# Experts in groups of four, each with a fixed pass of 128 more rows, in a two-layer transformer with a mixture of experts

**Profile.** One profiled execution on the slowest core, in us unless ns is written; L12 is line 12 of the kernel. 1 busy time (PEld: TensorE's weight loads), 2 busy tenths in 40 slices (PEclk: granted clock), 3 DMA queues, 4 the chain that ended last, 5 costly groups with the idle time before them and its releaser, 6 DMA issues.

```text
span 2119.3 us, 25838 instructions
## 1 busy us (share of the span) xinstructions
PE 1947.5 (92%) x8890; PEld 1358.8 (64%) x8891; DVE 1280.3 (60%) x2046; ACT 753.5 (36%) x1282; POOL 784.6 (37%) x1237
## 2 busy tenths in 40 slices
PE   7998899999999998988999999799999897987875
PEld 5873467888887884466888888567665476332332
DVE  7567667678745547467668854789937774111113
ACT  4256724334322346643334432312144631110010
POOL 0325766676401004766667610165612011111100
PEclk9999999999999999999999999999999997999998
DMA  4210122233224211122333232233222154899984
GB/s 161 90 63 24 58 90 101 108 109 119 92 96 143 95 58 41 56 81 83 109 119 109 91 105 102 104 109 126 101 79 80 70 209 188 353 423 422 424 372 180
DMA packets 44698, 293.71 MB, mean 139 GB/s; under 512 B 8188, under 2 KB 8444, under 8 KB 21424
## 3 DMA queue, kind: packets, MB, share of 16 engines
q1 hardware_dynamic: 32544, 253.30, 31.6%
q0 software_dynamic: 11040, 27.46, 3.5%
q10 hardware_dynamic: 1008, 11.53, 1.3%
HBM read 279.50 MB, written 25.17 MB: 144 GB/s over the span
## 4 chain that ended last, share of the span: by engine, by line
PE 77%; DVE 9%; DMA 7%; ACT 3%; issue 2%; POOL 0%; SPq 0%; ACTq 0%; DVEq 0%; POOLq 0%
PE bank L893 11%; PE bank L895 11%; PE bank L894 11%; DMA experts<-in_experts 6%; PE bank L1382 4%; PE bank L1106 3%; PE bank L1108 3%; PE bank L1107 3%; PE bank L1028 2%; PE bank L1042 2%; PE bank L1411 2%; PE bank L1137 2%; PE bank L1138 2%; PE bank L1139 2%; PE bank L1003 1%
## 5 line engine op out<-in xcount | busy, mean ns | idle before, releaser
L893 PE MATMUL bank<-h_high,w_high 128*128 128x512 f32 x1040 | 409.2, 393 | 17.1 <-ACT h_high L1749 12.5
L894 PE MATMUL bank<-h_low,w_high 128*128 128x512 f32 x1040 | 406.4, 391 | 0.0
L895 PE MATMUL bank<-h_high,w_low 128*128 128x512 f32 x1040 | 406.4, 391 | 0.0
L1637 ACT ACTIVATE w_high<-extra 128x2048 fp32r<-128x2048 f32 (+2 forms) x97 | 169.7, 1750 | 285.4 <-DVE w_low L2144 285.3
L2141 DVE TENSOR_SCALAR extra<-ring 128x2048 int32<-128x2048 int32 (+2 forms) x97 | 111.9, 1153 | 210.8 <-PE bank L895 114.9
L893 PEld LDWEIGHTS bank<-h_high,w_high 128*128 128x128 f32 x1040 | 196.4, 189 | 64.6 <-ACT w_high L1637 14.1
L894 PEld LDWEIGHTS bank<-h_low,w_high 128*128 128x128 f32 x1040 | 196.3, 189 | 41.1 <-issue 0.7
L895 PEld LDWEIGHTS bank<-h_high,w_low 128*128 128x128 f32 x1040 | 196.2, 189 | 41.3
L2144 DVE TENSOR_TENSOR w_low<-ring,extra 128x2048 fp32r<-128x2048 f32 (+2 forms) x97 | 204.7, 2111 | 3.3
L1382 PE MATMUL bank<-experts,rstd 128*64 128x512 f32 x496 | 142.7, 659 | 29.7 <-DMA experts<-in_experts 22.1
L1382 PEld LDWEIGHTS bank<-experts,rstd 128*64 128x64 f32 x496 | 46.3, 151 | 122.7 <-issue 121.6
(11 more groups left out here) (546 smaller groups left out, 4244.5 us busy)
## 6 DMA issues: line engine op xcount, KB each, us to landing
experts<-in_experts SPq DMA_DIRECT2D x29, 2048.0 KB, 31.1
ring<-in_w_ffn_in SPq DMA_DIRECT2D x44, 1024.0 KB, 4.8
experts<-in_experts SPq DMA_DIRECT2D x30, 1024.0 KB, 28.0
ring<-in_w_ffn_out SPq DMA_DIRECT2D x32, 704.0 KB, 4.0
ring<-in_w_feature SPq DMA_DIRECT2D x14, 1024.0 KB, 4.8
last_slot<-in_experts SPq DMA_DIRECT2D x5, 2048.0 KB, 30.7
ring<-in_w_rest SPq DMA_DIRECT2D x9, 1024.0 KB, 4.9
ring<-in_w_out SPq DMA_DIRECT2D x8, 1024.0 KB, 4.8
```

What stands on the lines that cost most here:

```text
L893: pe.matmul(dst, high[:, at], h_high[:, k, :], start=p == 0, stop=False)
L894: pe.matmul(dst, high[:, at], h_low[:, k, :], start=False, stop=False)
L895: return pe.matmul(dst, low[:, at], h_high[:, k, :], start=False, stop=p == KD - 1)
L1637: act.activation(w_high[par_][:, lo:words], w_part[par_][:, lo:words], ACT.Copy).then_inc(w_split, 1)
```

**Timings so far.**

| | us |
|---|---|
| median of 3 runs | 2121.64 (2119.43 to 2122.24) |
| span of the profiled execution | 2119.3 |
| PE busy | 1947.5 (92%) |
| DVE busy | 1280.3 (60%) |
| PE bank L1382 (gate and up of the fixed passes, one tile of the slots) busy | 142.7 |

**Computes.**

```python
def _hier_moe(x, w_rg, b_rg, w_re, b_re, w_gate, w_up, w_down):
    ...
    g_prob = jax.nn.softmax((xt @ w_rg).astype(f32) + b_rg.astype(f32), axis=-1)
    g_top, g_sel = lax.top_k(g_prob, 1)
    ...
    e_prob = jax.nn.softmax(e_in, axis=-1)
    e_top, e_idx = lax.top_k(e_prob, TOP_K)
    w = g_top * e_top / jnp.sum(e_top, axis=-1, keepdims=True)
    expert_id = g_sel * EXPERTS_PER_GROUP + e_idx
    combine = jnp.sum(jax.nn.one_hot(expert_id, N_EXPERTS, dtype=f32) * w[..., None], axis=1).astype(x.dtype)
    y = jnp.zeros_like(xt)
    for e in range(N_EXPERTS):
        h = jax.nn.silu(xt @ w_gate[e]) * (xt @ w_up[e])
        y = y + combine[:, e:e + 1] * (h @ w_down[e])
    return y.reshape(b, s, d)
```

**Patch.** Experts are taken four at a time, one of each group of experts, with at most 32 rows each: each fills a quarter of the columns of TensorE. Behind each of the first seven groups of four comes one fixed pass of 128 further rows of one of the four experts, whose weights are still in their slots; a register tells the slot. Further lists have 128 rows. Those that find no such pass are taken one by one in the loop, which loads the weights again and runs at least once. There are 15 fixed passes in place of 18, and the two kinds use two sets of tiles in turn. Loads are issued two experts at a time, each when its slot is free, which for the expert of the fixed pass is one pass later.

```diff
-ROWS = P // 2
-SPARE = 4
-STEPS = (NE + SPARE) // 2
-MAX_MORE = T * 2 // (ROWS + 1) - SPARE
-LISTS = 32
+ROWS = P // 4
+QUADS = NE // 4
+STEPS = 2 * QUADS - 1
+MAX_MORE = NE - 1
+LISTS = 48
 assert STEPS + MAX_MORE <= LISTS
 EXPERT_SLOTS = 5
 FIXED_SLOTS = EXPERT_SLOTS + 1
+EXPERT_AT = [p % 4 * QUADS + p // 4 for p in range(NE)]
...
-SHIFT_PAIR = 7
-SHIFT_ROWS = 6
-assert ROWS == 1 << SHIFT_ROWS and P == 1 << SHIFT_PAIR
+SHIFT_PASS = 7
+assert P == 1 << SHIFT_PASS
 BACK = (0, 1, 2, 3, 4, 7, 5, 6)
+
+
+def slot_word(e):
+
+    return (e + 1) % FIXED_SLOTS * EXPERT_WORDS
+
+
+def fixed(p):
+
+    return isinstance(p, int) and p < STEPS
+
+
+def pass_set(p):
+
+    return p % 2 if fixed(p) else 0
+
+
 OUT_NORM_TILES = [(3, 4), (4, 5), (5, 6), (6, 8), (0, 3)]
...
-        def loads_of(e):
-            slot = e % FIXED_SLOTS if e < NE else e % EXPERT_SLOTS
-            return slot, sum(f % FIXED_SLOTS == slot for f in range(min(e, NE))) + 1
-
         def expert_part(e, lo, n):
-            slot = e % FIXED_SLOTS if e < NE else e % EXPERT_SLOTS
-            return last_slot[:, lo:lo + n] if slot == EXPERT_SLOTS else experts[:, slot * EXPERT_WORDS + lo:slot * EXPERT_WORDS + lo + n]
-
-        xgt = rstd.rearrange("p c t -> p (c t)")
-        hh = cmix[0].rearrange("p (c d) -> p c d", c=2)
-        hgt = cmix[1][:, 0:2 * P]
+            at = slot_word(e) + lo
+            return all_slots[:, at:at + n]
+
+        xgt = [rstd.rearrange("p c t -> p (c t)"), tail[:, 0:2 * NQ * P]]
+        hh = [v.rearrange("p (c d) -> p c d", c=2) for v in (cmix[0][:], rt_tiles[0])]
+        hgt = [cmix[1][:, n * 2 * P:(n + 1) * 2 * P] for n in range(2)]
...
+            def load_gate(e):
+                sp.dma_start(expert_part(e, 0, KD * 2 * DE), a["experts"][e, :, 0:KD * 2 * DE]).then_inc(expert_in[e % FIXED_SLOTS], 16)
+
             def load_down(e):
-                slot = e % FIXED_SLOTS
-                sp.dma_start(expert_part(e, KD * 2 * DE, 2 * D), a["experts"][e, :, KD * 2 * DE:]).then_inc(expert_down_in[slot], 16)
-
-            def load_expert(e):
-                slot = e % FIXED_SLOTS
-                if e >= FIXED_SLOTS:
-                    sp.wait_ge(gated, (e - FIXED_SLOTS) // 2 + 1)
-                elif slot == EXPERT_SLOTS:
-                    sp.wait_ge(hrows_out, 16 * (NQ + 1))
-                sp.dma_start(expert_part(e, 0, KD * 2 * DE), a["experts"][e, :, 0:KD * 2 * DE]).then_inc(expert_in[slot], 16)
-                if e >= FIXED_SLOTS:
-                    sp.wait_ge(down_done, 2 * ((e - FIXED_SLOTS) // 2 + 1))
-                load_down(e)
+                sp.dma_start(expert_part(e, KD * 2 * DE, 2 * D), a["experts"][e, :, KD * 2 * DE:])\
+                  .then_inc(expert_down_in[e % FIXED_SLOTS], 16)
 
             sp.wait_ge(pe_done, done2("w_out2", KD - 1))
-            load_expert(EARLY_EXPERTS + 1)
+            sp.dma_start(plan, a["plan"]).then_inc(plan_in, 16)
+            load_gate(EARLY_EXPERTS + 1)
+            load_down(EARLY_EXPERTS + 1)
             sp.wait_ge(pe_done, done2("norm2", 2))
             load_down(EARLY_EXPERTS)
-            for e in range(EARLY_EXPERTS + 2, NE):
-                load_expert(e)
+            sp.wait_ge(hrows_out, 16 * (NQ + 1))
+            load_gate(EXPERT_SLOTS)
+            load_down(EXPERT_SLOTS)
             sp.wait_ge(planned, 1)
-            for n in range(SPARE):
-                e = sp.value_load(more_i[0:1, 0, n:n + 1], min_val=0, max_val=NE - 1)
-                slot = (NE + n) % EXPERT_SLOTS
-                before = max(f for f in range(NE) if f % FIXED_SLOTS == slot) // 2
-                sp.wait_ge(gated, before + 1)
-                sp.dma_start(expert_part(NE + n, 0, KD * 2 * DE), a["experts"][e, :, 0:KD * 2 * DE]).then_inc(expert_in[slot], 16)
-                sp.wait_ge(down_done, 2 * (before + 1))
-                sp.dma_start(expert_part(NE + n, KD * 2 * DE, 2 * D), a["experts"][e, :, KD * 2 * DE:]).then_inc(expert_down_in[slot], 16)
+            for e in range(FIXED_SLOTS, NE, 2):
+                free = [sp.value_load(more_i[0:1, 3, n:n + 1], min_val=1, max_val=STEPS)
+                        for n in EXPERT_AT[e - FIXED_SLOTS:e - FIXED_SLOTS + 2]]
+                for j in range(2):
+                    sp.wait_ge(gated, free[j])
+                    load_gate(e + j)
+                for j in range(2):
+                    sp.wait_ge(down_done, free[j] * 2)
+                    load_down(e + j)
+            sp.wait_ge(planned, 2)
             more = sp.value_load(steps_i[0:1, 0:1], min_val=0, max_val=MAX_MORE - 1) + 1
...
             def gate_up(p, at=None):
+                b, xt = bank[2 + pass_set(p)], xgt[pass_set(p)]
                 pe.wait_ge(x_turned, p * 2 + 2)
-                if not (isinstance(p, int) and p == 0):
+                if not fixed(p):
                     pe.wait_ge(hidden, p)
+                elif p >= 2:
+                    pe.wait_ge(hidden, p - 1)
                 if at is None:
-                    for e in (2 * p, 2 * p + 1):
-                        slot, loads = loads_of(e)
-                        pe.wait_ge(expert_in[slot], 16 * loads)
-                else:
+                    for e in range(2 * p, 2 * p + 4):
+                        pe.wait_ge(expert_in[e % FIXED_SLOTS], 16 * (e // FIXED_SLOTS + 1))
+                elif not fixed(p):
                     pe.wait_ge(more_in, p * 16 - 16 * (STEPS - 2))
-                    pe.wait_ge(planned, 1)
                 for k in range(KD):
                     if at is None:
-                        for s in range(2):
-                            ins = pe.matmul(bank[2][s * ROWS:(s + 1) * ROWS, :], xgt[:, k * P + s * ROWS:k * P + (s + 1) * ROWS],
+                        for s in range(4):
...
+                    ins = pe.transpose(bank[4][:, (2 * n + k) * P:(2 * n + k + 1) * P], hh[n][:, 1, k * P:(k + 1) * P], c("ident"))
                 ins.then_inc(h_turn_done, 1)
 
             def down(p, at=None):
+                ht_ = hgt[pass_set(p)]
                 pe.wait_ge(h_turned, p + 1)
                 if not (isinstance(p, int) and p == 0):
                     pe.wait_ge(y_evac, p * 2)
                 if at is None:
-                    for e in (2 * p, 2 * p + 1):
-                        slot, loads = loads_of(e)
-                        pe.wait_ge(expert_down_in[slot], 16 * loads)
...
-                    pe.wait_ge(planned, 1)
                 for hf in range(2):
                     for k in range(2):
                         w = KD * 2 * DE + k * D + hf * T
                         if at is None:
-                            for s in range(2):
-                                ins = pe.matmul(bank[5 + hf][s * ROWS:(s + 1) * ROWS, :], hgt[:, k * P + s * ROWS:k * P + (s + 1) * ROWS],
...
                     ins.then_inc(down_done, 1)
 
             x_turn(0)
-            for p in range(STEPS):
+            pe.wait_ge(planned, 1)
+            for p in range(0, STEPS - 1, 2):
+                at = pe.value_load(more_i[0:1, 2, p // 2:p // 2 + 1], min_val=0, max_val=(FIXED_SLOTS - 1) * EXPERT_WORDS)
                 gate_up(p)
                 x_turn(p + 1)
+                gate_up(p + 1, at)
                 h_turn(p)
                 down(p)
-            pe.wait_ge(planned, 1)
+                x_turn(p + 2)
+                h_turn(p + 1)
+                down(p + 1, at)
+            gate_up(STEPS - 1)
+            x_turn(STEPS)
+            h_turn(STEPS - 1)
+            down(STEPS - 1)
+            pe.wait_ge(planned, 2)
             more = pe.value_load(steps_i[0:1, 0:1], min_val=0, max_val=MAX_MORE - 1) + 1
 
             def slot_of(i):
-                return pe.value_load(more_i[0:1, 1, bass.ds(i, 1)], min_val=0, max_val=(EXPERT_SLOTS - 1) * EXPERT_WORDS)
...
                         act.wait_ge(gated, p)
-                    act.activation(xgt[:, hf * T:(hf + 1) * T], bank[hf][:], ACT.Copy).then_inc(x_turned, 1)
+                    elif p >= 2:
+                        act.wait_ge(gated, p - 1)
+                    act.activation(xgt[pass_set(p)][:, hf * T:(hf + 1) * T], bank[hf][:], ACT.Copy).then_inc(x_turned, 1)
 
             def act_silu(p):
                 act.wait_ge(gated, p + 1)
-                act.activation(hh[:, 0, :], bank[2][:, 0:DE], ACT.Silu).then_inc(silu2, 1)
...
+            act.wait_ge(planned, 2)
             for p in range(STEPS):
                 act_silu(p)
                 act_x_turn(p + 1)
...
+            r_do(dve.tensor_scalar(need, bank[0][:, 0:NE], float(ROWS), float(P - 1 - ROWS), ALU.max, ALU.add))
+            r_do(dve.tensor_copy(ends_i[:, 0, :], need))
+            r_do(dve.tensor_scalar(ends_i[:, 1, :], ends_i[:, 0, :], SHIFT_PASS, None, ALU.logical_shift_right))
+            r_do(dve.tensor_copy(lists, ends_i[:, 1, :]))
+
...
+            r_do(dve.tensor_tensor(quad_lists, ahead[:, member[3]], lists[:, member[3]], ALU.add))
+            r_do(dve.tensor_scalar(has, lists, 1.0, None, ALU.min))
```

(185 more changed lines are left out.)

23 lines of the change are left out of this document (11 added, 12 removed).

**Estimate beforehand.** Expert-weight loads were taken to bound the kernel: loads end near 2023 us, plus 14 for the last fixed pass, 24 for the end and 51 for four loop lists, 2112 less a little overlap, gives 2110 us (2076 to 2138).

**Outcome.** New time over old: 0.9899, so faster.

| | us |
|---|---|
| median after, 4 runs | 2098.92 (2097.63 to 2106.06) |
| median before, 4 runs | 2121.94 (2119.43 to 2122.84) |
| ratio after to before | 0.9899, 95% interval 0.9882 to 0.9917 |
| span of the profiled execution after | 2095.6 |

A forecast was written before the change was run, and what follows sets the result against it.

The forecast's parts named there:

- The weights bound the fixed passes: From about 1810 us on, expert weights bound the kernel: DMA engines always busy at 424 GB/s while TensorE has gaps.
- The extra fixed passes hide: Per group of four: two passes keep TensorE about 24 us, four loads take some 31 us, so the extra pass hides.
- The fixed part ends at 2061 less 24 us: Before the loop: loads end near 2023 us, then 14 us of last fixed pass; the 24 us are the kernel's end.
- Four lists left for the loop, 51 us: In the loop: four lists that find no fixed pass, each a serial pass of 12.65 us, 51 us together.
- The loop of six or seven lists that would have made it slower: Strongest opposing case: six or seven lists left, the loop ending the kernel at about 2140 us; slower was given 0.34.

**Why the prediction was right, and where its sizes were off.**

The forecast was 2110 us, faster; the measured median is 2098.92, inside the range. The mechanism held: weights bind, fewer loads shorten the end, and the extra passes hide. Two terms of the sum were off, in opposite directions.

**The main cause.** Four loads of expert weights fewer, and the extra passes no longer behind the last of them: 34 loads in place of 38, because rows beyond an expert's first ones use weights that still lie in its slot, in passes that run between the loads. In the kernel before, the last gate product of the fixed passes (those that run whatever the data) came 31.8 us after the one with experts 30 and 31, and this time went to the four spare loads. After the change these 31.8 us are gone. 5.6 us are given back while loads wait for slots, and 3.9 us between the router and the first gate product: 2.8 us for planning the lists on VectorE, where the forecast had 3, and 1.0 us in a first gather of 4.4 us in place of 3.4.

**The weights bound the fixed passes: right.** With one of the three MB left out of the loads from the fifth expert on, the fixed passes ended 196.9 us after the first gate product instead of 244.1. In the changed kernel the DMA engines moved 426 GB/s from 1850 to 1900 us, at a share of 1.01, that is, with all 16 busy throughout. The Trainium skill, "DMA: Bandwidth & Descriptors", section "Bandwidth", measures 425 GB/s for 16 MB from HBM to SBUF on one core, issued from GpSimd; this trace, with loads issued from SyncE, agrees.

**The extra fixed passes hide: right.** A group of four with its extra pass takes 25.9 us where weights don't delay it (forecast: about 24), against 33.1 us in the steady part of the changed kernel (1899.03 to 2031.48 us, four groups). With a quarter of the gate product left to each extra pass, which takes 37 us from TensorE, the kernel took 2097.08 us in place of 2098.92, and 3.8 us went from the stretch between the first and the last group's gate product.

**The fixed part ends at 2061 less 24 us: too early by 8 to 9 us.** Experts 6 to 31 were forecast to take 211 us from the first gate product's end, some 8 us of start and 7.8 us a load; they took 220.5 (1810.83 to 2031.35). The price was too low by some 4 us in all: in the kernel before the same 26 loads took 214.9 us (1808.82 to 2023.74). The other 5.6 us come, as far as the traces show, from the waits for slots, which the forecast did not price. Loads are issued two at a time and in order; where a pair holds the slot of the extra pass's expert, that load and all that stands behind it wait for that pass. So 8.6 MB moved from 1810 to 1840 us where the kernel before moved 12.3, and once more, from 1941.5 to 1951.5, the rate fell to 304 GB/s. With the early gates put first one profile won back 3.1 of the 5.6 us, but the time was 2098.33 us, no measurable change: the load that was put last then held up the second group. What another order could save stays open.

**Four lists left for the loop, 51 us: too many.** Two were left, at 12.65 us each, 25.3 us. This was the guess in the sum that the profile of before could not settle, and the largest error of all. The price of one pass was right to 0.1 us. The two errors work against each other: 2112 less 25.3, plus 8.6 for the fixed part and 0.6 for the end, is 2095.9 us, and the span after was 2095.6.

**The loop of six or seven lists that would have made it slower** did not come up; by the measured terms (2095.6 - 25.3 + 12.65 for each list) the change would break even with the span of before, 2119.3, near four lists. The forecast's own four lists would so have given 2120.9, no gain: that the kernel came out faster is in part luck, and the gain belongs to how these inputs spread the rows as much as to the scheme.

**Loads alone would not have been the lever.** With the four spare loads removed from the kernel before and its passes kept, it took 2114.57 us, 7.5 us faster, not 31.8: the three passes behind the last load then stood bare for 40.2 us. The changed kernel does both, fewer loads and passes between them.

**What to carry to other kernels.**

Where transfers bound a stretch, ask when the last one lands and how much work comes behind it; work that is placed between transfers is nearly free up to the gap (here 7 us for each group), work behind the last one costs its full time (here 12.4 us for each pass). In a queue that waits in program order, as SyncE's here, one late slot is a late start for every load behind it, and reordering can move the gap instead of closing it. When a sum holds a term that depends on the data, take it from the data or give the break-even first.

**What was unexpected in the hardware.**

TensorE's quarters ran four experts at once at nearly the full rate: one gate product of four experts in quarters of 32 columns took 7.05 us with 64 records, one of two experts in halves of 64 columns 6.87 us with 32, and one of a single expert over all 128 columns 6.88 us with 16. The Trainium skill, "TensorEngine Tiling (Array Packing)", section "Theoretical Speedup", gives up to four times where a dimension is at most 32; this trace agrees, with four experts in 1.02 times the time of one.

After waits of about 4 to 10 us for weights the same gate product took 8.4 to 10.0 us, against 7.0 us where nothing made TensorE wait; the granted clock was 0.88 from 1850 to 1900 us, a mean of its two levels (2.4 GHz for the greater part, 1.2 GHz for the rest), with TensorE busy 33.1 of 50 us, and 1.00 (2.4 GHz) in the run with the lighter loads, with TensorE busy 46.6 of 50 us:

```profile
1850.00:1900.00 50.00, 46.56 (x276) 18.57 (x277) 8.33 (x16) 5.49 (x11) 8.15 (x8) 1.00 0.96 381
```

How much of the end these longer gate products cost is not shown. In the last group nothing hid the 1.6 us (8.60 in place of 7.00); in the earlier ones the next loads were issued only as the gate product ended, but the DMA engines were mostly busy with other loads meanwhile.
